# Residual stream kept token-major, FFN up and down tiles in turn, in a two-layer hybrid step

## The diff under test

The residual stream x is held token-major: three chunks of 128 tokens on the partitions, 1024 features along the free axis. w_o and the down projection take the activation as the stationary operand and 512 weight columns as the moving one, so their sums come out token-major in six PSUM banks. The FFN is one stage of 66 tiles in the order a(i), g(i), down(i-1); up tiles use one bank for a and one for g, and the split product has two slots. The norms sum squares along the free axis on ScalarE; VectorE does residual and gain on whole chunks. The gain, which varies along the free axis, is spread over the partitions by matmuls (`spread_gain`). PE turns x to feature-major by f32 matmuls with a diagonal matrix of the reciprocal roots (`turn_context`, `turn_latent`). The first two tiles behind a passage go over the blocks together, three blocks apart (`two_tiles`). Sides 6 to 11 move into the last branch's stage, and 20 matmuls without use run in the middle passage (`stay_busy`). The output goes out in three transfers.

```diff
 for _name, _count in (("proj", 18), ("z", 8), ("out_ssd", 16), ("heads0", 8), ("heads1", 8),
-                      ("out_mla", 16), ("f", 8), ("out_fft", 16), ("w_o", 8),
-                      ("up0", 22), ("down0", 11), ("up1", 22), ("down1", 11)):
+                      ("out_mla", 16), ("f", 8), ("out_fft", 16), ("w_o", 8), ("ffn", 66)):
...
-        x = sb("x", [P, DB, T])
+        x = sb("x", [P, CHUNKS, D])
...
+        def stay_busy(pe, bank, n):
+            for _ in range(n):
+                pe.matmul(ps[:, bank, :], ident_bf[:, :], repeat(far_bf[:, 0, :], 4), start=True, stop=True)
...
+            def triple(i):
+                t = t0 + 3 * i - 1
+                static(up, t, i, True, i % 2)
+                static(up, t + 1, i, False, i % 2)
+                if last and i == FF_B - 1:
+                    last()
+                static(down, t + 2, i - 1, (i - 1) % 2)
+            static(up, t0, 0, True, 0)
+            static(up, t0 + 1, 0, False, 0)
+            triple(1)
+            base = t0 + 5
+            turns = (FF_B - 2) // RING - 1
             with eng.Fori(0, turns) as r:
-                for j in range(RING):
...
+                        where = r * (3 * RING) + t, r * 3 + t // RING, t % RING
+                        if n < 2:
+                            up(*where, r * RING + (2 + q), n == 0, q % 2)
+                        else:
+                            down(*where, r * RING + (1 + q), (1 + q) % 2)
+            for i in range(2 + turns * RING, FF_B):
+                triple(i)
...
-            pool.wait_ge(x_ready.sem, x_ready.at(LAYERS, DB))
-            pool.dma_start(o_x, x[:, :, :]).then_inc(stored, 16)
-            pool.wait_ge(stored, 16 * (2 * LAYERS + 1))
+            for c in range(CHUNKS):
+                pool.wait_ge(x_done.sem, x_done.at(LAYERS, c + 1))
+                pool.dma_start(o_x[:, c, :], x[:, c, :]).then_inc(stored, 16)
...
+            def two_tiles(L, t, banks, behind=3):
+                tile_in(L, t + 1)
+                first = h_lo_made.at(L, 1 if t == STAGES["proj"][0] else DB + 1)
+                for step in range(DB + behind):
+                    if step < DB:
+                        pe.wait_ge(h_lo_made.sem, first + step)
+                    for n, kk in ((0, step), (1, step - behind)):
+                        if 0 <= kk < DB:
+                            m = product(ps[:, banks[n], 0:T], [(*weights((t + n) % RING, kk), h_hi[:, kk, :], h_lo[:, kk, :])],
+                                        first=(kk == 0), last=(kk == DB - 1))
+                            if kk == DB - 1:
+                                m.then_inc(used.sem, 1)
...
+            def spread_gain(L, which, s):
+                if s == 0:
+                    pe.wait_ge(gain_in.sem, gain_in.at(L, which + 1))
+                else:
+                    pe.wait_ge(gain_taken.sem, gain_taken.at(L, 2 * which + s))
+                for k in range(DB):
+                    bank = ((1, 3), (6, 7))[which][k // 4]
+                    m = pe.matmul(ps[:, bank, k % 4 * P:(k % 4 + 1) * P],
+                                  coef[:, 3 * which + 2, k, s:s + 1].broadcast_to([P, P]), ident, start=True, stop=True)
+                m.then_inc(gain_made.sem, 1)
+            def token_product(b, j, hi, lo, first, last):
+                c, f = b // 2, b % 2
+                cols = slice(c * P, (c + 1) * P)
+                wh, wl = weights(j, 0, n=512, at=f * 512)
+                return product(ps[:, b, :], [(hi[:, cols], lo[:, cols], wh, wl)], first=first, last=last)
+            def turn_context(L, which):
+                pe.wait_ge(diag_ready.sem, diag_ready.at(L, CHUNKS * which + 1))
+                for k in range(DB):
+                    m = pe.matmul(ps[:, k // 4, k % 4 * P:(k % 4 + 1) * P], x[:, 0, k * P:(k + 1) * P], diag[:, 0, :],
+                                  start=True, stop=True)
+                    if k % 4 == 3:
+                        m.then_inc(h_turned.sem, 1)
+            def turn_latent(L, which):
+                def part(c, k):
+                    at = k % 2 * LAT + (c - 1) * P
+                    return pe.matmul(ps[:, 2 + k // 2, at:at + P], x[:, c, k * P:(k + 1) * P], diag[:, c, :],
+                                     start=True, stop=True)
+                pe.wait_ge(diag_ready.sem, diag_ready.at(L, CHUNKS * which + 2))
+                for k in range(4):
+                    part(1, k)
+                pe.wait_ge(diag_ready.sem, diag_ready.at(L, CHUNKS * which + 3))
+                for b in range(4):
+                    for k in (2 * b, 2 * b + 1):
+                        if b >= 2:
+                            part(1, k)
...
                 side(L, 0)
                 side(L, 1)
-                pe.wait_ge(caches_free.sem, caches_free.at(L, 1))
-                columns(L, 0)
-                columns(L, 1)
+                pe.wait_ge(rows_out.sem, rows_out.at(L, 1))
                 side(L, 2)
-                columns(L, 2)
-                norm_sum(L, 1, wide, None, {5: lambda: side(L, 3)})
-                columns(L, 3)
+                turn_context(L, 0)
+                pe.wait_ge(rows_out.sem, rows_out.at(L, 2))
+                side(L, 3)
+                pe.wait_ge(rows_out.sem, rows_out.at(L, 4))
+                for g in range(4):
+                    columns(L, g)
+                turn_latent(L, 0)
                 t0 = STAGES["proj"][0]
-                tile_in(L, t0)
-                tile_product(t0, 0, h_hi, h_lo, (h_lo_made, h_lo_made.at(L, 1)), 4)
+                two_tiles(L, t0, (6, tile_bank(t0 + 1, 4)))
...
-                out_project(L, "out_fft", 2)
-                side(L, 6)
-                side(L, 7)
-                project(L, "w_o", y_hi, y_lo, (y_lo_made, y_lo_made.at(L, 3 * DB + 1)))
-                columns(L, 6)
-                columns(L, 7)
-                added_sum(L, 1)
-                side(L, 8)
-                side(L, 9)
-                columns(L, 8)
-                columns(L, 9)
-                norm_sum(L, 6, mix)
...
+                def between(k):
+                    if k in (2, 4):
+                        spread_gain(L, 0, k // 2 - 1)
+                    for g in range(6, SIDE):
+                        if k == FFN_SIDES[g] + 2:
+                            columns(L, g)
+                    for g in range(6, SIDE):
+                        if k == FFN_SIDES[g]:
+                            side(L, g)
+                out_project(L, "out_fft", 2, between)
+                t0 = STAGES["w_o"][0]
+                for k in range(DB):
+                    t = t0 + k
+                    if k in (1, 3):
+                        spread_gain(L, 1, k // 2)
+                    pe.wait_ge(lo_made.sem, lo_made.at(L, t + 1))
+                    pe.wait_ge(y_lo_made.sem, y_lo_made.at(L, 3 * DB + k + 1))
+                    if k == 0:
+                        pe.wait_ge(gain_taken.sem, gain_taken.at(L, 2))
+                        pe.wait_ge(cols_taken.sem, cols_taken.at(L, SIDE // 2))
+                    for b in range(6) if k else W_O_BANKS:
+                        if k == 0 and b in (0, 2):
+                            pe.wait_ge(taken.sem, taken.at(L, t0 - 1 + b // 2 + AHEAD))
+                        m = token_product(b, t % RING, mixed_block(in_hi, k), mixed_block(in_lo, k), k == 0, k == DB - 1)
+                        if k == DB - 1 and b in (1, 3):
+                            m.then_inc(chunk_made.sem, 1)
+                    m.then_inc(used.sem, 1)
+                pe.wait_ge(gain_taken.sem, gain_taken.at(L, 4))
+                stay_busy(pe, 7, 14)
+                turn_context(L, 1)
+                stay_busy(pe, 7, 6)
+                turn_latent(L, 1)
+                def up(t, turn, j, i, a, slot):
+                    if isinstance(i, int) and i == 0:
+                        if a:
+                            pe.wait_ge(gain_taken.sem, gain_taken.at(L, 4))
+                            two_tiles(L, t, (6, 7))
+                        return
+                    tile_in(L, t, 2 if isinstance(i, int) and i < 2 else 3)
+                    tile_product(t, j, h_hi, h_lo, bank=6 if a else 7)
+                def down(t, turn, j, i, slot):
+                    pe.wait_ge(lo_made.sem, lo_made.at(L, t + 1))
+                    pe.wait_ge(y_lo_made.sem, y_lo_made.at(L, i + (4 * DB + 1)))
+                    first, last = (isinstance(i, int) and i == n for n in (0, FF_B - 1))
+                    for b in range(6):
+                        m = token_product(b, j, y_hi[:, slot, :], y_lo[:, slot, :], first, last)
+                        if last and b in (1, 3):
+                            m.then_inc(chunk_made.sem, 1)
+                    m.then_inc(used.sem, 1)
+                ffn_stage(pe, up, down)
+                t = STAGES["ffn"][0] + 3 * FF_B - 1
+                down(t, t // RING, t % RING, FF_B - 1, (FF_B - 1) % 2)
...
+            def post_squares(L, which, last):
```

(166 more changed lines are left out.)

460 lines of the change are left out of this document (185 added, 275 removed).

## The program it belongs to

```python
def trunk_layer(x, cvec, lw, ctx):
    sh1, sc1, g1, sh2, sc2, g2 = adaln_params(cvec, lw["w_ada"], lw["b_ada"])
    h = rms_norm(x, lw["g_pre_mix"]) * (1 + sc1) + sh1
    mix, ctx_out = token_mixing(h, lw, ctx)            # ends in ... @ lw["w_o"]
    x = x + g1 * rms_norm(mix, lw["g_post_mix"])
    h = rms_norm(x, lw["g_pre_ffn"]) * (1 + sc2) + sh2
    x = x + g2 * rms_norm(conv_mlp(h, lw), lw["g_post_ffn"])
    return x, ctx_out

def conv_mlp(h, lw):
    u = dwconv_centred(h @ lw["w_up"], lw["conv_ffn_w"], lw["conv_ffn_b"])
    a, g = jnp.split(u, 2, axis=-1)
    return (jax.nn.silu(a) * g) @ lw["w_down"]
```

## Where the time went without the edit

| | us |
|---|---|
| median of 3 runs | 1954.85 |
| the profiled execution | 1955.97 |
| its span | 1954.2 |
| PE busy | 1795.0 (92%) |
| VectorE busy | 1110.2 (57%) |
| ScalarE busy | 887.6 (45%) |
| PE waiting for h_lo, five waits in all | 27.3 |
| first product with h, layer 0 | begins at 52.09 |

### Its profile

How to read it: one execution, slowest core, us unless ns; L and a number is a source line. 1 busy time by engine, 2 the same in 40 slices (tenths; PEclk the granted TensorE clock), 3 DMA queues, 4 the chain that set the end, 5 groups by cost and what they waited for, 6 DMA issues and landing times.

```text
span 1954.2 us, 31272 instructions
## 1 busy us (share of the span) xinstructions
PE 1795.0 (92%) x10806; PEld 1639.8 (84%) x10806; DVE 1110.2 (57%) x1803; ACT 887.6 (45%) x1536; POOL 35.8 (2%) x58
## 2 busy tenths in 40 slices
PE   4897999989999899999979889988999998999995
PEld 2884898669999789999959668967899996999994
DVE  1757655664334577367366567466542447764754
ACT  2644644663343454344354366266533345433432
POOL 1000000000000000000000000000000000000000
PEclk9999999999999989999989999999999998999998
DMA  7330334114344623443633213432232553333331
GB/s 311 130 108 23 111 119 130 55 65 133 123 160 146 233 87 129 162 129 120 248 105 108 86 57 98 130 108 78 73 128 87 194 204 142 128 118 130 123 123 55
DMA packets 56323, 244.15 MB, mean 125 GB/s; under 512 B 6368, under 2 KB 6448, under 8 KB 52624
## 3 DMA queue, kind: packets, MB, share of 16 engines
q1 hardware_dynamic: 49824, 181.43, 28.5%
q0 software_dynamic: 6384, 61.21, 8.0%
HBM read 238.64 MB, written 3.96 MB: 124 GB/s over the span
## 4 chain that ended last, share of the span: by engine, by line
PE 60%; issue 22%; DVE 10%; ACT 6%; DMA 1%; DVEq 0%; ACTq 0%; POOL 0%; SPq 0%; POOLq 0%
PE ps L1352 17%; PE ps L1354 16%; PE ps L1353 16%; PE ps L1428 2%; ACT w_hi L1580 1%; PE ps L613 1%; PE ps L642 1%; ACT region L896 1%; PE ps L676 1%; PE ps L1399 1%; DVE w_lo L1832 1%; PE ps L628 1%; DMA raw<-in_weights 1%; DVE region L1146 1%; PE ps L685 1%
## 5 line engine op out<-in xcount | busy, mean ns | idle before, releaser
L1580 ACT ACTIVATE w_hi<-raw 128x1024 fp32r<-128x1024 f32 x344 | 364.3, 1059 | 669.9 <-PE ps L1354 668.9
L1352 PE MATMUL ps<-h_hi,w_hi 128*128 128x384 f32 x1632 | 561.6, 344 | 30.8 <-DVE h_lo L1836 27.3
L1353 PE MATMUL ps<-h_lo,w_hi 128*128 128x384 f32 x1632 | 553.0, 339 | 0.0
L1354 PE MATMUL ps<-h_hi,w_lo 128*128 128x384 f32 x1632 | 552.8, 339 | 0.0
L1832 DVE TENSOR_TENSOR w_lo<-raw,w_hi 128x1024 fp32r<-128x1024 f32 x280 | 348.6, 1245 | 357.7 <-ACT w_hi L1580 313.1
L1352 PEld LDWEIGHTS ps<-h_hi,w_hi 128*128 128x128 f32 x1632 | 309.5, 190 | 46.2 <-DVE h_lo L1836 21.4
L1352 PE MATMUL ps<-in_hi,w_hi 128*128 128x384 f32 x992 | 338.0, 341 | 9.2 <-DVE w_lo L1832 4.7
L1354 PE MATMUL ps<-in_hi,w_lo 128*128 128x384 f32 x992 | 334.8, 338 | 0.0
L1353 PE MATMUL ps<-in_lo,w_hi 128*128 128x384 f32 x992 | 334.8, 337 | 0.0
L1353 PEld LDWEIGHTS ps<-h_lo,w_hi 128*128 128x128 f32 x1632 | 310.3, 190 | 1.1 <-issue 0.5
L1354 PEld LDWEIGHTS ps<-h_hi,w_lo 128*128 128x128 f32 x1632 | 309.9, 190 | 0.0
(11 more groups left out here) (256 smaller groups left out, 1692.3 us busy)
## 6 DMA issues: line engine op xcount, KB each, us to landing
raw<-in_weights SPq DMA_DIRECT2D x346, 512.0 KB, 3.3
region<-in_ada POOLq DMA_DIRECT2D x18, 2048.0 KB, 11.2
mix<-in_ada POOLq DMA_DIRECT2D x2, 1536.0 KB, 23.4
wide<-in_ada POOLq DMA_DIRECT2D x2, 1536.0 KB, 7.0
region<-in_ada POOLq DMA_DIRECT2D x2, 1536.0 KB, 7.3
region<-in_state POOLq DMA_DIRECT2D x2, 1024.0 KB, 5.2
region<-in_ada POOLq DMA_DIRECT2D x4, 512.0 KB, 8.4
out_state<-wide POOLq DMA_DIRECT2D x4, 512.0 KB, 4.3
```

Of the source, the lines that this page charges most:

```text
L1352: pe.matmul(out, ah, bh, start=start, stop=False)
L1353: pe.matmul(out, ah, bl, start=False, stop=False)
L1354: m = pe.matmul(out, al, bh, start=False, stop=stop)
L1580: act.activation(w_hi[:, j % AHEAD, :], raw[:, nxt, :], ACT.Copy).then_inc(hi_made.sem, 1)
```

## A guess before measuring

PE was taken to bound the kernel in its tile stages, and a serial chain on ScalarE and VectorE in the passages. The sum was 1954.85 - 58 + 30 + 50, about 1976 us, in a range of 1948 to 1994.

## Timing with the edit

Slower: a run takes 2.3% more time than it did.

The changed kernel takes 1998.72 us (median of 4 runs, 1996.73 to 2000.57) against 1954.63 us before: a ratio of 1.0227, with a 95% interval of 1.0209 to 1.0244, or 44 us more. The span of the profiled execution went from 1954.2 to 1996.9 us. PE's busy time rose from 1795.0 to 1812.4 us, that is by 17 of the 43 us; in the rest PE shows no matmul.

A forecast was written before the change was run, and what follows sets the result against it.

The forecast's parts named there:

- 58 us saved in the passages: Waits on the serial ScalarE and VectorE chain shrink: about 16 at the turn, 22 middle, 16 tail, 4 start.
- 30 us more work on PE: PE's added work: 17 us spreading gains, 7 us for sides 8 and 9, some 6 us columns and 512-column matmuls.
- 50 us of a new wait in the FFN: Each of 44 down tiles waits 1.15 us, restart included, for the low half VectorE makes after a(i)'s taps.
- The strongest way to a faster kernel: FFN: VectorE's taps start earlier, the low half comes in time; about 1927 us without that wait; chance of faster 0.15.
- the tail: Last product to the end of the span: 28.9 us before, estimated 12.5 us, saving about 16 us.
- The chain on VectorE: Passages: the new chain has few, long steps, estimated at 30 us (turn), 25 (each middle passage) and 12.5 (tail).
- Spreading the gains: On PE: 64 f32 matmuls of 128 columns; five took 1.31 us, so 17 us more.

## Looking back

### Why the direction was right and the size wrong

The forecast was 1976 us, 21 more than before, as 58 us saved in the passages, 30 us more work on PE and 50 us of a new wait in the FFN. Measured were 1998.72 us, 44 more and above the 1994 at which the forecast's range ends.

**The main cause of the slower kernel was forecast, and it is the FFN's order.** The down tile now stands one tile behind the next a tile, and the low half of its product was made only behind that a tile's taps. With nothing but that one VectorE operation moved ahead of the taps the kernel took 1960.68 us, 36.5 us less, which is most of the 44. VectorE ran its operations in the order of its program: at 42 of the 44 down tiles the high half that the low half is made from was done 2 us before the low half began, and the taps ran in between. The Trainium skill ("TensorE: Matmul & The Clock Gate", section "Architectural detail: the array is 16× 32×32, not 1× 128×128") calls VectorE's queue strict first in, first out, and the traces agree. The size was put too high, at 1.15 us a tile and 50 in all. The move freed 42 tiles, since the last down tile of a layer still waits, and 36.5 over 42 is 0.87. The strongest way to a faster kernel, that the low half comes in time after all, did not happen: it still ended 0.65 us behind the g tile's end, where it had been 0.8.

**The step that failed is the saving in the passages: 58 us forecast, 31 measured** (2.0 at the start, 3.6 and 3.9 in the middle, 8.1 at the turn, up to the end of the third tile each, and 13.4 in the tail). The forecast counted up to the end of the second tile, and took it for granted that work behind it goes on as before. Up to there, and in the tail, 46 us were saved; the third tile, 3.7 to 3.8 us longer at each of four places, took 15 back. Three things stand behind most of the missing 27:

- *The pair ends together.* The first two tiles, gone over together, end 2 us apart instead of 4. The third tile needs what the first one frees at its end: its place for weights and, in the FFN, its PSUM bank, which VectorE's taps must empty. In the middle passages the bank came last (the weights were ready 1.7 us earlier): PE waits 2.1 us there and then mostly runs for some 3 us at the 1.2 GHz level, with a granted clock of 0.80 over that tile. At the start and the turn the weights came last. With the two tiles gone over one after the other the kernel took 11.9 us less, and the second tile ended no later.
- *The idle matmuls cost time.* The last six stand between two steps that PE has to do. Without all twenty the kernel took 6.2 us less. They had been put at nothing. In the traces 2.4 us of that are the two tiles' earlier start; some 3 us are a third tile at full clock, of which it is not shown that the idle matmuls decide it.
- *The chain on VectorE was longer than estimated.* It took a weight split and the residual of the last chunk ahead of the first diagonal. With the diagonal made earlier and the split later 6.9 us went, on top of the other edits; the traces show 5.4 of them in the middle passages.

By the measured times they make 25 of the 27 us, each known to within some 5. In the tail the saving was 13.4 instead of 16.4.

**PE's additional work was near.** The two stretches outside the passages grew by 43.1 and 30.7 us. Without the FFN's 36.5 and 11.4 of the wait below, 26 are left for the added work, where 30 were forecast; with the two waits read from the traces (32.2 and 10.2) it is 31. Spreading the gains was put at 17 and is 12 to 14: making all of its matmuls twice cost 12.2 us.

**One wait was not seen:** in the last branch's stage PE made the columns of a side before VectorE had taken those before, and waited 3.1 us a layer. Moving them one tile took 11.4 us off, because the granted clock fell behind the wait as well.

So the sum that was measured is -31 + 36.5 + 11.4 + 26, or 43, in which the 26 is what the others leave. That the forecast came within 22 us is in part luck: with the FFN's wait at its 36.5 us instead of 50 it would have been some 35 too low.

The three edits named first (the low half earlier, the two tiles one after the other, no idle matmuls) add up to what they take off alone: together they left 1943.49 us, 0.6% ahead of the kernel before, and with the columns, a table load and VectorE's order in the middle passage mended as well 1926.02 us, 1.5% ahead. So the new layout is faster once its order of operations is mended; which part of it brings the gain was not tested apart.

### What to carry to other kernels

When a consumer is moved closer to its producer, follow the operand through the in-order queue that makes it, and compare its time with the start of the next tile: here one operation, a microsecond late at 42 tiles, cost 36.5 us, and moving it up in that queue was the whole mend. When the next tiles need the buffers that two tiles free, weights or PSUM banks, let the two end a tile apart; and count a passage up to the point where the old rhythm is back, not up to the first tiles behind it.

### What the runs showed of the hardware

A wait on PE of 2 to 3 us can cost more than itself. Behind the wait of 3.1 us the granted clock was 0.82 over the next 9.5 us, and 1.00 in the kernel that differed in that wait alone. At the third tile of layer 0's FFN the matmuls first ran 0.17 us apart behind a wait of 2.1 us, then 0.32 apart from 713.88 to 717.08, the step from the 2.4 to the 1.2 GHz level, and then 0.17 again: the fall came 1.5 us after PE had resumed.

The fall did not come every time. Behind that wait of 2.1 us, in the kernels that keep the pairing and the idle matmuls, the third tile's granted clock was 0.80 seven times and 1.00 once; without the idle matmuls it was 1.00 both times. At the start and the turn, where no idle matmuls run, PE waits 1.2 us and, behind a small matmul, another 0.9 us ahead of the third tile, and the clock over that tile was 0.80 or 0.81 in six of ten cases and 1.00 in four. Whether idle matmuls decide it stays open; without them the passage ahead of it showed 0.81 instead of 0.88, so the time at the lower level may only have moved.

ScalarE loaded two tables at the head of the layer loop, one for the square and one for the root, 1.28 us each; with a root put first one load served both. The Trainium skill, "ScalarE: Activation LUTs", section "Table sets: the hidden batching unit", says that calls are to be batched by set, and that cheap functions lie in every set. The traces agree: behind the load for a root at 996.72 weight copies, squares and roots ran without another one. At the head of the loop it was the order that decided: with the square first, the root behind it had to load again.
